# A two-block transformer kernel on one core: PEER layer from two passes over the expert tables to gathered rows of the chosen experts

### Which function is being tuned?

```python
def peer_ffn(hn, wq, subkeys, down, up):
    q = (xt @ wq).reshape(N, H, 2, PEER_DKEY // 2)
    s = jnp.einsum('nhpd,hpkd->nhpk', q, subkeys).astype(jnp.float32)
    s_half, i_half = lax.top_k(s, K)
    cand_s = (s_half[:, :, 0, :, None] + s_half[:, :, 1, None, :]).reshape(N, H, K * K)
    ...
    top_s, pos = lax.top_k(cand_s, K)
    eidx = jnp.take_along_axis(cand_i, pos, axis=-1)
    gate = jax.nn.softmax(top_s, axis=-1)
    ...
        u = down[ec]
        act = jax.nn.gelu(jnp.einsum('cd,chkd->chk', xc, u).astype(jnp.float32)) * gc
        return jnp.einsum('chk,chkd->cd', act.astype(up.dtype), up[ec])
```

### Which lines change?

The two tables are laid out on the host as one, with 16,384 rows of 8 KB: the `down` row of an expert and its `up` row behind it. In the kernel both passes go. A pick is one of a token's 128 experts; picks are worked off in the order of the heads, first for tokens 0 to 127, then for tokens 128 to 255, one token on each partition. For every pick POOL issues one indirect load, which brings to each of the 128 partitions the 8 KB row of that partition's expert: 256 loads of 1 MB, into 14 buffers (12 halves of the weight ring and two in scratch). A buffer is filled again when TensorE has finished with the four picks it belongs to.

- VectorE chooses the experts of a pair of heads in 11 steps (`choose`); the first pair's ahead of everything, each further pair's between the first 11 dots of the pair before. For each pick it makes a dot product of the token with the `down` half, 1024 wide, with its sum into one column (`dot`). For that it needs the normalized tokens with their gains, which it makes ahead of PEER (`xg`), from a gain row that ScalarE's queue loads.
- ScalarE makes, for each four picks, the gelu of the four dots, times the gates, and four 128x128 matrices with the weights on the diagonal (`spread_weights`). It makes the exponentials of the gates once per pair (`exp_gates`).
- TensorE multiplies each diagonal with the `up` half of the rows, in two f32 products of 512 columns, and sums over the 128 picks of a token in two PSUM banks (`weigh`).
- The first 128 tokens are added, normalized and stored while the picks of the last 128 are worked off.
- SP's 256 table loads go. The POOL queue's space for descriptors goes from 1024 to 2048 bytes per partition. The row of the last normalization's gains is loaded ahead of PEER.
- To free semaphores, some that counted different early loads are merged, and waits count accordingly (among them `bias_in`, `mem_landed`, `bias_rows_in`, `late_in`); a few scratch tiles move.

The core of the diff:

```diff
-    arrays["peer_down_2"] = inputs["peer_down_2"].reshape(NKEYS, P, KT, P).transpose(0, 3, 2, 1).reshape(NKEYS, P, D)
+    arrays["peer_rows"] = np.concatenate([inputs["peer_down_2"][0], inputs["peer_up_2"][0]], axis=1)
...
+        PICKS_OF = PH * TOPK
+        ROW = 2 * D
+        ROW_SLOTS = [SLOT // 2 * r for r in range(2 * RING)] + [SCR, SCR + ROW]
+        NROWS = len(ROW_SLOTS)
+        picked_rows = [piece(at, ROW) for at in ROW_SLOTS]
+        QUAD = 4
+        QUADS = TT * PICKS_OF // QUAD
+        PAIRS = TT * PH // 2
+        PICKED = 2 * TOPK
+        PAIR_QUADS = PICKED // QUAD
...
+        xg = scratch(7168, TT, D)
...
+            def weigh(k):
+                pe.wait_ge(S("weights_spread"), k + 1)
+                t = k // (QUADS // TT)
+                for x in range(QUAD):
+                    j = QUAD * k + x
+                    for c in range(2):
+                        mm = nc.tensor.matmul(bank[4 + 2 * t + c][:, :], lhsT=diag_w[:, k % 2, x, :],
+                                              rhs=picked_rows[j % NROWS][:, D + 512 * c:D + 512 * c + 512],
+                                              start=j % PICKS_OF == 0, stop=j % PICKS_OF == PICKS_OF - 1)
+                mm.then_inc(S("rows_used"), 1)
+
+            pe.wait_ge(S("scores_copied"), 4)
+            for k in range(QUADS):
+                weigh(k)
...
+            act.dma_start(gpeer[:, :], w["norm_ffn_2"].partition_broadcast(P)).then_inc(S("sk_in"), 16)
+            act.dma_start(gfin[:, :], w["norm_final_2"].partition_broadcast(P)).then_inc(S("sk_in"), 16)
...
+            def exp_gates(n):
+                act.wait_ge(S("gate_shift"), n + 1)
+                for x in range(2):
+                    a = 2 * n + x
+                    ins = nc.scalar.activation(gates[:, TOPK * a:TOPK * a + TOPK], cv[:, a // PH, a % PH, :], ACT.Exp,
+                                               bias=top_sum[:, 0, a:a + 1], accum_out=top_sum[:, 1, a:a + 1])
+                ins.then_inc(S("gate_exp"), 1)
+
+            def spread_weights(k):
+                act.wait_ge(S("dots_done"), QUAD * (k + 1))
+                four = slice(QUAD * k, QUAD * k + QUAD)
+                chain(nc.scalar.activation(hidden[:, four], dots[:, four], ACT.Gelu_apprx_tanh))
+                act.wait_ge(S("gates_ready"), k // PAIR_QUADS + 1)
+                for j in range(QUAD * k, QUAD * k + QUAD):
+                    ins = nc.scalar.activation(weight[:, j:j + 1], hidden[:, j:j + 1], ACT.Copy, scale=gates[:, j:j + 1])
+                chain(ins)
+                if k >= 2:
+                    act.wait_ge(S("rows_used"), k - 1)
+                for x in range(QUAD):
+                    j = QUAD * k + x
+                    ins = nc.scalar.activation(diag_w[:, k % 2, x, :], ident[:, :], ACT.Copy, scale=weight[:, j:j + 1])
+                ins.then_inc(S("weights_spread"), 1)
...
+            exp_gates(0)
+            for k in range(QUADS):
+                if k % PAIR_QUADS == 6 and k // PAIR_QUADS + 1 < PAIRS:
+                    exp_gates(k // PAIR_QUADS + 1)
+                spread_weights(k)
+                if k == FIRST_OUT + 1:
+                    square_final(0)
+                if k == FIRST_OUT + 3:
+                    store(0)
+            nc.scalar.activation(stat[:, 1, 1:2], eps[:, :], ACT.Sqrt)
+            square_final(1)
+            store(1)
             act.wait_ge(S("stored"), 16 * TT)
 
...
+            dve.wait_ge(S("sk_in"), 48)
+            for t in range(TT):
+                nc.vector.scalar_tensor_tensor(out=xg[:, t, :], in0=h[:, t, :], scalar=stat[:, 2, t:t + 1],
+                                               in1=gpeer[:, :], op0=ALU.mult, op1=ALU.mult)
...
+            def row_numbers(n):
+                nc.vector.scalar_tensor_tensor(out=pick_rows[:, PICKED * n:PICKED * n + PICKED], in0=keys_of[:, 0, :],
+                                               scalar=float(NKEYS), in1=keys_of[:, 1, :], op0=ALU.mult,
+                                               op1=ALU.add).then_inc(S("rows_picked"), 1)
...
+            def choose(n, step):
+                t, head = n // (PAIRS // TT), 2 * (n % (PAIRS // TT))
+                if step < 4:
+                    best_keys(t, 2 * head + step)
+                elif step == 4:
+                    pair_sums(t, 2 * head)
+                elif step < 7:
+                    best_sums(t, head + step - 5)
+                elif step == 7:
+                    shift_gates(n)
+                    rows_and_columns()
+                elif step < 10:
+                    key_numbers(t, 2 * head, step - 8)
+                else:
+                    row_numbers(n)
+
+            def dot(j):
+                dve.wait_ge(S(f"rows_in_{j % NROWS}"), 16 * (j // NROWS + 1))
+                if j >= 2:
+                    dve.wait_ge(S("dots_done"), j - 1)
+                nc.vector.scalar_tensor_tensor(out=spare[:, j % 2, :], in0=picked_rows[j % NROWS][:, 0:D], scalar=1.0,
+                                               in1=xg[:, j // PICKS_OF, :], op0=ALU.mult, op1=ALU.mult,
+                                               accum_out=dots[:, j:j + 1]).then_inc(S("dots_done"), 1)
+
+            def add_picked(t):
+                dve.wait_ge(S("rows_used"), QUADS // TT * (t + 1))
+                for c in range(2):
+                    hs = h[:, t, 512 * c:512 * c + 512]
+                    nc.vector.tensor_tensor(hs, hs, bank[4 + 2 * t + c][:, :], ALU.add).then_inc(S("h_final"), 1)
...
+            for step in range(STEPS_OF):
+                choose(0, step)
+            for j in range(TT * PICKS_OF):
+                n, x = j // PICKED, j % PICKED
+                dot(j)
+                if n + 1 < PAIRS and x < STEPS_OF:
+                    choose(n + 1, x)
+                if n == 0 and x == 0:
+                    norm_gates(0)
+                if n + 1 < PAIRS and x == PICKED - 2:
+                    norm_gates(n + 1)
+                if j == QUAD * FIRST_OUT:
+                    add_picked(0)
+                if j == QUAD * FIRST_OUT + 14:
+                    norm_final(0)
+            add_picked(1)
+            norm_final(1)
...
+            pool.wait_ge(S("peer_scores"), 8)
+            for j in range(TT * PICKS_OF):
+                if j % PICKED == 0:
+                    pool.wait_ge(S("rows_picked"), j // PICKED + 1)
+                if j >= NROWS:
+                    pool.wait_ge(S("rows_used"), (j - NROWS) // QUAD + 1)
+                nc.gpsimd.indirect_dma_start(out=picked_rows[j % NROWS], out_offset=None, in_=w["peer_rows"],
+                                             in_offset=bass.IndirectOffsetOnAxis(ap=pick_rows[:, j:j + 1], axis=0)).then_inc(
+                                                 S(f"rows_in_{j % NROWS}"), 16)
 
...
-            dn = w["peer_down_2"]
-            upt = w["peer_up_2"][0].rearrange("(i p) d -> i p d", p=P)
-            sp.wait_ge(S("tile_done"), tile_no["xo", 1, 1] + 1)
-            for n in range(LATE_AT + len(later) - RING, LATE_AT + len(later)):
-                half_ready(sp, n, 0)
-            for n in range(TILES):
-                if n >= PR:
-                    sp.wait_ge(S("table_used"), n - PR + 1)
-                src = dn[n] if n < NKEYS else upt[n - NKEYS]
-                sp.dma_start(tab[n % PR], src).then_inc(landed[n % PR][0], 16)
...
-    nc = _bacc.Bacc("TRN2", target_bir_lowering=False, num_devices=1, dynamic_dma_scratch_size=1024)
+    nc = _bacc.Bacc("TRN2", target_bir_lowering=False, num_devices=1, dynamic_dma_scratch_size=2048)
```

More of the change, by code:

```diff
@@ L80, in distance_buckets @@
     return (np.arange(BUCKETS)[:, None] == bucket[None, :]).astype(np.float32)
-NLATE = 6
+NLATE = 8
 class Chain:
@@ L418, in build @@
+        top_sum = small[:, 512:560].rearrange("p (c a) -> p c a", c=3)
+        dots = small[:, 560:816]
+        hidden = small[:, 816:1072]
+        weight = small[:, 1072:1328]
+        spare = nT[:, :, :].rearrange("p (x k) t -> p x (k t)", x=2)
+        squares = gpeer
         iota16 = iota[:, 0:TOPK]
+        STEPS_OF, FIRST_OUT = 11, QUADS // TT + 4
         SCORES_ORDER = (4, 6, 5, 7)
-        SCORES_COPIED = {q: n + 2 for n, q in enumerate(SCORES_ORDER)}
-        TOP_TILES, GATE_FROM, GROUPS_OF_4 = 73, 78, T // 4
@@ L423, in build @@
-        piece_cost = [1.8] * (TT * 16) + [3.8] + [1.3] * (TT * PH - 1) + [4.6] + [3.8] * 8
-        pieces_at = [[] for _ in range(NKEYS)]
-        for n in range(len(piece_cost)):
-            pieces_at[int(sum(piece_cost[:n]) / sum(piece_cost) * TOP_TILES)].append(n)
-        gates_at = [[] for _ in range(NKEYS)]
-        for g in range(GROUPS_OF_4):
-            gates_at[GATE_FROM + g * (NKEYS - GATE_FROM) // GROUPS_OF_4].append(g)
-        tile_of = {g: t for t, groups in enumerate(gates_at) for g in groups}
@@ L432, in gated_before @@
-        def gated_before(t):
-            return 4 * sum(len(groups) for groups in gates_at[:t])
-        def gate_bank(g):
```

(11 more changed lines are left out.)

374 lines of the change are left out of this document (76 added, 298 removed).

### Where does the old version spend its time?

One profiled execution on the slowest core, in us unless ns is written; L12 is line 12 of the kernel. 1 busy time (PEld: TensorE's weight loads), 2 busy tenths in 40 slices (PEclk: granted clock), 3 DMA queues, 4 the chain that ended last, 5 costly groups with the idle time before them and its releaser, 6 DMA issues.

```text
span 1889.7 us, 26480 instructions
## 1 busy us (share of the span) xinstructions
PE 1684.9 (89%) x10821; PEld 1332.6 (71%) x10821; DVE 893.6 (47%) x1524; ACT 717.7 (38%) x1435; POOL 26.3 (1%) x39
## 2 busy tenths in 40 slices
PE   6999987567666777899999999999999999999998
PEld 6988553233323324589658699999999988888886
DVE  4673320000000001327633369998888976666665
ACT  4552121010101001334534254435777755455454
POOL 2000000000000000010000000000000000000000
PEclk9999988888888878999999999999999999999999
DMA  9534459999999999414040135545444355555554
GB/s 346 188 134 149 178 231 421 421 421 421 421 421 421 421 421 384 169 48 154 1 178 12 56 123 183 185 157 180 145 134 131 127 167 193 195 191 193 196 191 144
DMA packets 84169, 418.38 MB, mean 221 GB/s; under 512 B 13070, under 2 KB 15811, under 8 KB 51151
## 3 DMA queue, kind: packets, MB, share of 16 engines
q1 hardware_dynamic: 73440, 398.59, 56.3%
q10 hardware_dynamic: 10606, 18.06, 2.8%
HBM read 415.55 MB, written 1.06 MB: 220 GB/s over the span
## 4 chain that ended last, share of the span: by engine, by line
PE 69%; DMA 19%; DVE 7%; PEld 2%; ACT 1%; issue 1%; SPq 1%; PEldq 0%; ACTq 0%; DVEq 0%
DMA arena<-in_w_dram 19%; PE bank L1549 18%; PE bank L1520 17%; PE bank L861 10%; PE bank L741 5%; PE bank L1083 4%; PE bank L1537 3%; PE bank L1234 2%; PE bank L1001 1%; PEld bank L861 1%; DVE tab_lo L2518 1%; SPq L2697 1%; DVE nT L693 1%; PE bank L553 1%; PE bank L578 1%
## 5 line engine op out<-in xcount | busy, mean ns | idle before, releaser
L2518 DVE TENSOR_TENSOR tab_lo<-arena,tab_hi 128x1024 fp32r<-128x1024 f32 x256 | 312.3, 1224 | 115.7 <-ACT tab_hi L1950 113.7
L1083 PE MATMUL bank<-arena 128*32 128x512 f32 x1536 | 230.5, 754 | 143.4 <-DMA arena<-in_w_dram 141.8
L1950 ACT CAST tab_hi<-arena 128x1024 fp32r<-128x1024 f32 x256 | 267.5, 1046 | 0.5 <-PEq L484 0.5
L1083 PEld LDWEIGHTS bank<-arena 128*32 128x32 f32 x1536 | 63.8, 133 | 282.6 <-issue 280.6
L1520 PE MATMUL bank<-x_hi,tab_lo 128*128 128x256 f32 x1024 | 145.1, 285 | 3.9 <-DVE tab_lo L2518 3.9
L1520 PE MATMUL bank<-x_hi,tab_hi 128*128 128x256 f32 x1024 | 148.3, 288 | 0.0
L2192 DVE TENSOR_TENSOR arena<-arena,bank 128x512 f32<-128x512 f32 x8 | 5.5, 688 | 299.9 <-PE bank L1101 299.9
L1520 PE MATMUL bank<-nT_lo,tab_hi 128*128 128x256 f32 x1024 | 144.5, 284 | 0.0
L1549 PE MATMUL bank<-tab_hi,e_hi 128*128 128x512 f32 x512 | 137.4, 389 | 1.8 <-DVE arena L2557 1.8
L1549 PE MATMUL bank<-tab_hi,e_lo 128*128 128x512 f32 x512 | 137.3, 389 | 0.0
L1549 PE MATMUL bank<-tab_lo,e_hi 128*128 128x512 f32 x512 | 137.3, 389 | 0.0
(11 more groups left out here) (409 smaller groups left out, 2305.1 us busy)
## 6 DMA issues: line engine op xcount, KB each, us to landing
arena<-in_w_dram SPq DMA_DIRECT2D x192, 1024.0 KB, 21.0
arena<-in_peer_down_dram SPq DMA_DIRECT2D x128, 512.0 KB, 3.8
arena<-in_peer_up_dram SPq DMA_DIRECT2D x128, 512.0 KB, 4.3
arena<-in_packed_first_dram SPq DMA_DIRECT2D x28, 1024.0 KB, 7.7
arena<-in_packed_later_dram SPq DMA_DIRECT2D x28, 1024.0 KB, 7.3
arena<-in_mem_w_dram ACTq DMA_DIRECT2D x8, 1024.0 KB, 9.7
arena<-in_packed_later_dram SPq DMA_DIRECT2D x2, 816.0 KB, 15.0
arena<-in_packed_later_dram SPq DMA_DIRECT2D x2, 768.0 KB, 20.0
```

The source lines that it names most:

```text
L1083: mm = nc.tensor.matmul(dst[SLOTS * e:SLOTS * e + SLOTS, :], lhsT=lhsT, rhs=moe_weights(step, e)[:, k, :], start=k == 0 and step in (0, 2, ...
L1950: nc.scalar.copy(tab_hi[n % HI][:, :], tab[n % PR]).then_inc(S("table_hi"), 1)
L2518: nc.vector.tensor_tensor(tab_lo[n % PR][:, :], tab[n % PR], tab_hi[n % HI][:, :].bitcast(F32), ALU.subtract).then_inc(S("table_lo"), 1)
```

### How fast was the old version?

| | |
|---|---|
| median of 3 runs | 1894.45 us |
| span of the profiled execution, first to last instruction | 1889.7 us |
| the execution's time around the span | not given for this one; the median of the runs is 4.8 us above the span |
| PEER, first score product to last table product | 1094.8 to 1882.1 us |
| TensorE's granted clock, mean over the span | 0.949 of 2.4 GHz |
| bytes read from HBM | 415.55 MB, of which the two PEER tables are 134.2 |

### What did the forecast say?

TensorE was taken to bound PEER (776.4 of 782.2 us), with gather bytes pacing it afterwards. First landing 1120.4, gathers 635, bubbles 10 and end 19 give span 1784; plus 4.8, 1789 us, range 1766 to 1850 (with most rivals, to 2050).

### What happened to the run time?

Change in run time: -5.6%.

The changed kernel took 1785.63 us (median of four runs, 1785.56 to 1786.36), the kernel before 1892.47 (four runs): a ratio of 0.9435, 95% interval 0.9417 to 0.9452. The profiled execution took 1786.36 us, its span 1784.3. From VectorE's first operation of PEER to the end of the span it was 793.7 us (1095.96 to 1889.7); now it is 688.9 (1095.39 to 1784.3).

What follows compares the result with a forecast made beforehand.

Steps and rivals of the forecast that it cites:

- First choice: Before the first gather: VectorE chooses two heads' experts in 18 us from 1096, so the first gather issues at 1114.0.
- Gathers: PEER's 256 loads of 1 MiB at 421 GB/s: 2.49 us each, 635 us from first landing to last.
- Rival 2: PEER's gathers: scattered rows slower than blocks; at 2.93 us end 1890. Chance 0.04 no change, 0.08 smaller gain.
- Bubbles: Gather stretch of PEER: time lost when buffers are freed late, taken as 10 us, between 0 and 26.
- POOL: Issue of each gather in PEER: estimated 1.4 us by likeness to another POOL pass, hidden behind the 2.49 us transfer.
- Rival 1: PEER's 256 issues on POOL set the pace and slow the kernel; break-even 2.94 us per gather. Chance 0.20.
- TensorE: Weighted sums in PEER: 512 products make 445 us, 6.9 per four picks, hidden beside 9.96 us of transfers.
- Rival 3: PEER's sums: TensorE becomes the bound at half clock, 891 us of products, end 2030. Chance 0.03.
- Ring: PEER's fourteen row buffers last 34.9 us, 18.6 from landing to release; about 10 us are spare.
- VectorE's lateness: First 11 dots of a pair, with choices between: VectorE falls 6.8 us behind, then makes it up.
- Rival 4: PEER's gathers do not overlap: 6.4 us each, 1638 in all, end 2776. Chance 0.05.
- End: After the last landing: dot, ScalarE, TensorE, additions, normalization and store, 18.5 us, 19 with waits.

Runs made afterwards that it cites:

- the run with POOL at 3.38 us: The changed kernel with a 128x2048 clearing on POOL ahead of each gather; 2006.06 us, ratio 1.0608 to the kernel before.
- the short dots: The changed kernel with VectorE's dots over 8 of the 1,024 columns; 1787.17 us.

### Why was the prediction right?

The forecast was 1789 us, a span of 1784 and 4.8 around it. Measured: span 1784.3, and 2.06 around it (1786.36 less 1784.3). So 2.7 of the 3.4 us between forecast and median are the last term, which I had taken from a median and not from the same execution; the kernel before, too, has 1.7 to 1.9 around the span in every run for which both are known.

- *Ahead of PEER.* Costed at nothing: the first choosing operation stands at 1095.39, the first PEER operation of the kernel before at 1095.96.
- *First choice.* First gather forecast for 1114.0, measured 1114.55; first landing 1120.4, measured 1120.38 as the first dot. That the second agrees so closely is luck: from the start of the gather to the landing it is 5.8 us where I had 6.4, which makes up for the later start.
- *Gathers.* 2.49 us each and 635 in all were right for the rate: 420 GB/s for 630 us, though rows are scattered. Rival 2 falls. (It should have said 32,768 rows, 256 x 128.) The 358 GB/s of the Trainium skill (SBUF — State Buffer, Summary: rules for kernel authors) for transfers from HBM do not hold here either; the measured 420 decide.
- *Bubbles.* "I take 10" came out as 9, but not for my reason. That the size agrees is luck. I had put them on the ring, and no landing waited for the ring of fourteen. One DMA engine that falls behind the others makes most of it. With the last gather it ends 6.5 us after the middle one of the sixteen; on the way eight loads of instructions delayed the landings by 0.96 us each, 7.7 us. The step that failed is the one that counts a gather as landed when the mean engine is done; it lands with the last one. The store of the first 128 tokens, 0.52 MB between the gathers, makes another 1.2 us, by its bytes at 421 GB/s and by the two longer steps between last completions, 2.95 and 3.22, around 1530. The ring did run dry once for the other engines, at a share of 0.61 from 1650 to 1652, but the late engine still had rows to fetch, and the landings kept their 2.48.
- *POOL.* 1.4 us by likeness; measured 0.94 and 0.30 between two issues when no dot runs beside, 1.16 and 0.30 on average. It was idle for 279 us until TensorE freed buffers. Rival 1 lost on its price; the run with POOL at 3.38 us shows how near the edge lay. The estimate of 10.9 us that I drew from the Trainium skill (GPSIMD Engine Reference, Performance pitfalls for Q7 kernels) was more than ten times the measured 0.94: that rule for small reads does not price an indirect load.
- *VectorE.* Dot with its sum 1.47; measured 1.225 and 0.082. Hidden, as the short dots show.
- *ScalarE.* 2.75 per four picks; measured 2.4, from 1765.89 to 1768.28 for the last four. Hidden.
- *TensorE.* 445 us at full clock and 6.9 per four; measured 7.13 per four at clock 1.00, and 500.5 us in all at a mean granted clock of 0.92 (64 x 7.13 / 0.92 is 496). Rival 3 falls in the form in which it stood; by its own numbers its end was 2035, not 2030. The last four took 8.54 us where I had 6.9, since they began at a granted clock of 0.50, 1.2 GHz (from 1768 to 1770).
- *Ring.* "About 10 us are spare": the median time to landing is 16.4 us, that of the quickest gather 5.8, so 10.6. VectorE's lateness uses most of it, as I had put it: two buffers fewer, 5 us, already cost 6.9 us dot to dot, and with eight buffers the sign turns. Rival 4 falls.
- *End.* 19 us after the last landing; measured 19.7 from the last dot's start, with TensorE 1.6 longer and the rest a little shorter.

### What carries over to other kernels?

When gathered rows replace a dense pass, price four things separately: the bytes at the rate that long blocks reach in the same trace, the issue on the one engine that issues, the way of a buffer from landing to release, and the start and end that nothing hides. The last two decide the remaining per cent and the sign: here eight buffers instead of fourteen turned a gain of 5.6% into a loss of 6.6%. Look for the transfer's last engine, not its mean, before calling a gap a bubble.

### What had not been expected of the hardware

- The issue of a gather with a dot beside it is prolonged: alone POOL takes 0.94 us for it, beside a dot that ran from 1120.38 to 1121.61 it took from 1120.95 to 1122.41. With short dots none is longer than 1.23. The Trainium skill (SBUF — State Buffer, Who interferes with whom) says that a VectorE instruction with two inputs in SBUF contends with a GpSimd instruction that reads SBUF; the dot has two such inputs, and the gather reads its row numbers there (`small` in its rows), so the trace agrees.
- The gathers end with one late DMA engine: share 0.06 to 0.07 for the last 4 us. Twenty-nine more instruction loads in queue 14 made the stretch dot to dot 13.2 us longer; four fewer in queue 8 changed nothing. Eight of the loads delayed a landing by 0.96 us each, three times what a row of as many bytes (8 KB) takes (0.31). The Trainium skill (DMA: Bandwidth & Descriptors, Latency and other measured facts) names two engines that are usually slower, and suspects the descriptor rings of GpSimd's transfers, without certainty. The trace doesn't number the engines, so whether the late one is one of those two stays open; what these runs add is that most of the delay comes with instruction loads.
- The busy share is not a measure of bytes when few gathers are in flight. With POOL slow, the same 630 us have a share of 0.91 at 311 GB/s; with eight buffers 0.76 at 302:

```profile
1125.00:1755.00 630.00, 432.63 (x736) 175.30 (x736) 339.98 (x800) 129.47 (x454) 537.66 (x373) 0.79 0.91 311
```
